# Last up chunk by token groups, and three borders between phases, in a streaming encoder step

## What was changed

1. Latents: the products of the first three tiles are issued in the order in which their x tiles and weight pieces arrive. A weight piece is used for the tiles that are there, and a late tile catches up with the pieces so far.
2. The first projection weights of the prompt attention are loaded at the end of the latents' loads. The first stream's cached keys are loaded during the prompt attention, to other places; at the border only the small row of masks is loaded ahead of the second stream's keys.
3. The first weights of the gated attention are loaded and split during the window attention, and its first two projections are issued at the end of that phase. Its bias sums use other PSUM banks.
4. In a trunk, the last chunk goes by token groups: up products in the order a0 a1 b0 b1 a2 b2, and convolution, gate and split for each group of 384 tokens by itself. Two tiles, not four, have their two earlier chunks summed ahead, and the pairs of PSUM banks turn by three. The transposes for the next layer begin after tile 4, not 3, and other banks take the last ones. The gain for the normalisation is loaded one step later, and the last down weights lie in other places, which are free only when five of the six up products are done.

```diff
...
             arrive(lambda t: sp.dma_start(c.XM[:, t, :], A["xT"][t]).then_inc(xld[t], 16),
                    lambda k: sp.dma_start(raw(k), A["w_lat"][k]).then_inc(wld[k], 16))
+            sp.dma_start(M.wk[:], A["w_uk"][0:2].rearrange("h p s n -> p s h n")).then_inc(M.wl, 16)
+            sp.dma_start(M.wq[:], A["w_uq"][0:2].rearrange("h p s n -> p h s n")).then_inc(M.wl, 16)
             sp.dma_start(nrm[:], A["lat_norm"].partition_broadcast(P)).then_inc(ld, 16)
...
-            pe.wait_ge(xlo, HEAD)
-            for k in range(KD):
+            came = []
+
+            def with_x(t):
+                pe.wait_ge(xlo, t + 1)
+                for k in came:
+                    tile(t, k)
+                if t == HEAD - 1:
+                    for k in came:
+                        kpe(0, k)
+
+            def with_w(k):
                 pe.wait_ge((wlp, wlv)[k % 2], k // 2 + 1)
-                for t in range(HEAD):
+                tiles = {0: 1, 1: 1, 2: 2, 3: 2, 4: 2}.get(k, HEAD)
+                for t in range(tiles):
                     last = tile(t, k)
                     if k == KD - 1:
                         last.then_inc(prj, 1)
-                last = kpe(0, k)
+                if tiles == HEAD:
+                    last = kpe(0, k)
+                came.append(k)
+                return last
+
+            pe.wait_ge(xlo, 1)
+            for k in range(KD):
+                last = with_w(k)
+                if k in (1, 4):
+                    with_x(1 + k // 4)
             last.then_inc(kp, 1)
...
                 h = slice(2 * r, 2 * r + 2)
-                if r:
-                    sp.wait_ge(pa, index(r - 1, "q", 1, 2) + 1)
+                sp.wait_ge(pa, index(r - 1, "q", 1, 2) + 1)
                 sp.dma_start(wk[:], A["w_uk"][h].rearrange("h p s n -> p s h n")).then_inc(wl, 16)
...
-            load(0)
...
+                if r == 1:
+                    cache = A["c_ckvT"][0].rearrange("p q (g n) -> p (q g) n", n=512)
+                    sp.dma_start(c.XM[:, 6:9, 512:], cache[:, 0:3, :]).then_inc(M.kl[0], 16)
+                    sp.dma_start(M.cache_end[:], cache[:, 3, :]).then_inc(M.kl[0], 16)
+            sp.wait_ge(pd, DVE_BEFORE[-1])
+            sp.dma_start(M.T[64:96, 0:PAST], A["c_kpeT"][0]).then_inc(M.kl[0], 16)
...
-    cacheT = [c.XM[:, 4 * b:4 * b + 4, 512:] for b in range(2)]
+    cacheT = [[c.XM[:, 6 + n, 512:] for n in range(3)] + [M.cache_end[:]], [c.XM[:, n, 512:] for n in range(4)]]
...
-            for b in range(NB):
+            sp.dma_start(M.KT[96:97, 0:NB * P], A["mla_own"]).then_inc(ol_, 16)
+            for b in range(1, NB):
                 if b >= 2:
                     sp.wait_ge(sc, b - 1)
-                sp.dma_start(cacheT[b % 2], A["c_ckvT"][b].rearrange("p q (g n) -> p (q g) n", n=512)).then_inc(kl[b % 2], 16)
+                cache = A["c_ckvT"][b].rearrange("p q (g n) -> p (q g) n", n=512)
+                if b % 2:
+                    sp.dma_start(c.XM[:, 0:4, 512:], cache).then_inc(kl[1], 16)
+                else:
+                    sp.dma_start(c.XM[:, 6:9, 512:], cache[:, 0:3, :]).then_inc(kl[0], 16)
+                    sp.dma_start(M.cache_end[:], cache[:, 3, :]).then_inc(kl[0], 16)
                 sp.dma_start(kpeT[b % 2][64:96, 0:PAST], A["c_kpeT"][b]).then_inc(kl[b % 2], 16)
-                if b == 0:
-                    sp.dma_start(M.KT[96:97, 0:NB * P], A["mla_own"]).then_inc(ol_, 16)
...
+        w, prj = G.w, G.prj
+        c.sb("gla_w_place", [P, w.size // 4 + 8])
+    BEGUN = 0 if ret else 2
+    bank = lambda n: (n if ret else n + 1) % 2
...
-                if s < TILES:
+                if BEGUN <= s < TILES:
                     project(s)
...
+                if i == 1:
+                    sp.wait_ge(prj, TILES)
+                    G.w.load(sp, 0)
...
+            def project_gla(t):
+                if t:
+                    pe.wait_ge(suk, len(SUMS))
+                xs = slice(t * P, (t + 1) * P)
+                for k in range(KD):
+                    if t == 0:
+                        G.w.wait(pe, k)
+                    last = mm3(nc, PS[:, 1 - t, 0:384], (c.xTh[:, k, xs], c.xTl[:, k, xs]), (G.w.hi[:, k, :], G.w.lo[:, k, :]), k == 0, k == KD - 1)
+                last.then_inc(G.prj, 1)
...
                     decay_sums()
+                    project_gla(0)
+                    project_gla(1)
...
+                if s > TILES:
+                    if s == TILES + 1:
+                        act.wait_ge(prj, TILES)
+                    G.w.make_hi(act, 0, range(4 * (s - TILES - 1), 4 * (s - TILES)))
...
-    TAIL_AFTER = (0, 1, 2, 4, 5)
-    tail_pair = lambda t: t if t < 4 else (t - 4) % 3
-    f_banks = lambda t: 4 if t >= 4 and t % 2 == 0 else 6
+    tail_pair = lambda t: t % 3
+    f_banks = lambda t: 0 if t in (4, 6, 8) else 6
+    F_AFTER = {4: (0,), 5: (1,), 6: (2,), 7: (3,), 8: (4, 5)}
+    CONVS = 2 * NJ + 4
+    GROUPS = ((0, GRP, GRP), (GRP, 2 * GRP, GRP), (2 * GRP, SEQ, UW - 2 - 2 * GRP))
...
+            def split_gate_group(g):
+                pool.wait_ge(ghd, LAST + g + 1)
+                nc.gpsimd.tensor_tensor(gz[1][g][:], gf[:, g * GRP:(g + 1) * GRP], gz[0][g][:].bitcast(F), ALU.subtract).then_inc(gs, 1)
 
             def step(j, par):
                 halos(j)
@@ -1941,10 +2014,12 @@
             split_gate(0, 0)
             pairs(pool, step)
             halos(LAST)
+            split_gate_group(0)
+            split_down(LAST, None)
+            split_gate_group(1)
...
-                pe.wait_ge(ad, 1 + ADDED + (0 if t < 4 else TAIL_AFTER[t - 4] + 1))
+                pe.wait_ge(ad, 1 + ADDED + max(t - 2, 0))
...
-            up(LAST)
+            for p, (ab, q) in enumerate(ORDER0):
+                if q == 0:
+                    pe.wait_ge(us, 2 * LAST + ab + 1)
+                pe.wait_ge(ur, 6 * LAST + (-2, -1, 1, 2, 0, 5)[p])
+                up_part(ab, q)
             pe.wait_ge(gs, LAST - 1)
             pe.wait_ge(dsp, LAST - 1)
             pe.wait_ge(ur, 6 * NJ)
-            for t in range(4):
-                tail_two(t)
-            pe.wait_ge(gs, LAST + 1)
+            tail_two(0)
+            tail_two(1)
             pe.wait_ge(dsp, LAST + 1)
             for t in range(NT):
-                if t >= 4:
+                if t >= 2:
                     tail_two(t)
                 tail_end(t)
-                if more and t >= 3:
-                    f_t(t - 3)
+                if more:
+                    for f in F_AFTER.get(t, ()):
+                        f_t(f)
             if more:
                 for t in range(NT - 3, NT):
...
+            def centre_group(g):
+                a, _, n = GROUPS[g]
+                if g == 0:
+                    act.wait_ge(gr, LAST)
+                for ab in range(2):
+                    act.wait_ge(ur, 6 * LAST + ((1, 3), (2, 4), (5, 6))[g][ab])
+                    if g == 2:
+                        act.wait_ge(hl, 2 * LAST + ab + 1)
+                    nc.scalar.activation(cv[:, ab, 2 + a:2 + a + n], u[:, ab, 2 + a:2 + a + n], ACT.Identity, bias=cw[:, ab, col4(LAST, 3)],
+                                         scale=cw[:, ab, col4(LAST, 2)]).then_inc(c0, 1)
+
+            def silu_group(g):
+                a, _, n = GROUPS[g]
+                act.wait_ge(cvd, 2 * LAST + 2 * g + 1)
+                nc.scalar.activation(cv[:, 0, 2 + a:2 + a + n], cv[:, 0, 2 + a:2 + a + n], ACT.Silu).then_inc(si, 1)
+
+            def hi_group(g):
+                act.wait_ge(gr, LAST + g + 1)
+                nc.scalar.activation(gz[0][g][:], gf[:, g * GRP:(g + 1) * GRP], ACT.Copy).then_inc(ghd, 1)
...
-            for ab in range(2):
-                act.wait_ge(cvd, 2 * LAST + ab - 1)
-                act.wait_ge(sk, 2 * LAST + ab - 1)
-                for q in range(3):
-                    take(ab, q, 6 * LAST + 3 * ab + q)
-                centre_tap(LAST, ab, 6 * LAST + 3 * ab + 3)
-            hi_down(LAST, None)
-            silu_and_hi(LAST, None)
+            for p, (ab, q) in enumerate(ORDER0):
+                if q == 0:
+                    act.wait_ge(cvd, 2 * LAST + ab - 1)
+                    act.wait_ge(sk, 2 * LAST + ab - 1)
+                take(ab, q, 6 * LAST + p)
+                if p == 2:
+                    centre_group(0)
+                if p == 3:
+                    centre_group(1)
+                    silu_group(0)
+                    hi_group(0)
+                if p == 4:
+                    hi_down(LAST, None)
+                    silu_group(1)
+                    hi_group(1)
+            centre_group(2)
+            silu_group(2)
+            hi_group(2)
...
+            def conv_group(g):
+                a, _, n = GROUPS[g]
+                for ab in range(2):
+                    i = 2 * LAST + 2 * g + ab
+                    out = cv[:, ab, 2 + a:2 + a + n]
+                    dve.wait_ge(c0, i + 1)
```

(107 more changed lines are left out.)

69 lines of the change are left out of this document (35 added, 34 removed).

## The program it belongs to

```python
def even_mixer(...):      # layer 0
    q_lat, kv_lat, kpe_raw, rq, rk, rv, rg = _split(x @ w_in, EVEN_SIZES)
    q_nope, q_pe = mla_queries(q_lat, pos, q_norm, w_uq)
    ckv, kpe = mla_latent_rows(kv_lat, kpe_raw, pos, kv_norm)
    a = mla_prompt(q_nope, q_pe, ckv, kpe, w_ukv)      # or mla_sample, with the cached latents
    r, ret_s = retention(rq, rk, rv, rg, pos, ret_s0, ret_norm)
    out = jnp.concatenate([a, r], -1) @ w_out
def odd_mixer(...):       # layer 1
    gq, gk, gv, gg, ga, sq, sk, sv = _split(x @ w_in, ODD_SIZES)
    y_gla, gla_s = gla(gq, gk, gv, gg, ga, gla_s0, w_a2, b_a, gla_norm)
    a = swa_prompt(q, k, v, sinks_hg)                  # or swa_sample
    out = jnp.concatenate([y_gla, a], -1) @ w_out
def conv_ffn(x, conv_prev, w_up, conv_w, conv_b, w_down):
    u = x @ w_up
    ue = jnp.concatenate([conv_prev, u], 1)            # two earlier frames
    c = conv_b + sum(ue[:, j:j + T] * conv_w[j] for j in range(3))
    a, b = jnp.split(c, 2, axis=-1)
    return (jax.nn.silu(a) * b) @ w_down, ue[:, -2:]
# after each mixer and each conv_ffn: x = layer_norm(DN_ALPHA * x + f, g, b)
```

## The kernel as it stood

| what | value |
|---|---|
| median of the timed runs (lowest, highest) | 3154.3 us (3151.47, 3155.53) |
| the profiled execution's own time | 3158.42 us |
| its span | 3156.7 us |
| TensorE matmul (PE) busy | 2973.2 us, 94% |
| VectorE / ScalarE / GpSimd busy | 1649.6 / 1032.7 / 839.4 us |
| 80 to 120 us: PE busy, granted clock | 29.12 of 40 us, 0.87 |
| 1690 to 1740 us (end of layer 0): PE, GpSimd busy, clock | 32.78, 40.41 of 50 us, 0.79 |
| 1950 to 1980 us (window attention to gated attention): PE busy, clock | 19.83 of 30 us, 0.75 |
| 3100 to 3157 us (the end): PE, VectorE busy, clock | 32.23, 37.63 of 57 us, 0.84 |

### Its profile

The page is one execution under the profiler, slowest core; times in us unless marked ns, Lnnn a source line. Parts: engine busy times, 40 slices in busy tenths (PEclk is TensorE's granted clock), DMA queues, the critical chain, the costliest instruction groups (busy, mean ns, idle before and its releaser), DMA issues. The chain is left out here.

```text
span 3156.7 us, 42325 instructions
## 1 busy us (share of the span) xinstructions
PE 2973.2 (94%) x15759; PEld 2609.2 (83%) x15759; DVE 1649.6 (52%) x2579; ACT 1032.7 (33%) x2001; POOL 839.4 (27%) x700
## 2 busy tenths in 40 slices
PE   8899789998999999999997898998999999999996
PEld 6455457886889999999996897997889999999995
DVE  3466224566545555555555443345445555555555
ACT  4334212233342232223223353334342222322323
POOL 1245211111132233322336000011132223232325
PEclk9999899998999999999998997998999999999998
DMA  2100331113111111111111111113111111111111
GB/s 104 39 8 8 119 135 43 38 38 112 41 59 40 40 40 46 41 47 40 41 40 65 49 35 39 28 42 115 41 52 47 40 40 40 47 41 45 40 40 73
DMA packets 71879, 160.47 MB, mean 51 GB/s; under 512 B 19194, under 2 KB 33675, under 8 KB 70708
## 3 DMA queue, kind: packets, MB, share of 16 engines
q1 hardware_dynamic: 70612, 150.51, 15.1%
q0 software_dynamic: 1152, 8.39, 0.7%
HBM read 144.42 MB, written 15.11 MB: 51 GB/s over the span
## 5 line engine op out<-in xcount | busy, mean ns | idle before, releaser
L124 PE MATMUL psum<-xT_hi,tk_whi 128*128 128x384 f32 x2112 | 711.4, 337 | 2.9 <-POOL tk_wlo L1892 1.6
L125 PE MATMUL psum<-xT_lo,tk_whi 128*128 128x384 f32 x2112 | 710.2, 336 | 0.0
L126 PE MATMUL psum<-xT_hi,tk_wlo 128*128 128x384 f32 x2112 | 710.1, 336 | 0.0
L2272 DVE TENSOR_TENSOR x_or_mix<-x_or_mix,psum 128x512 f32<-128x512 f32 x684 | 466.0, 688 | 220.9 <-PE psum L126 220.6
L124 PEld LDWEIGHTS psum<-xT_hi,tk_whi 128*128 128x128 f32 x2112 | 397.6, 188 | 5.7 <-ACT tk_u L2128 4.2
L125 PEld LDWEIGHTS psum<-xT_lo,tk_whi 128*128 128x128 f32 x2112 | 397.6, 188 | 1.6
L126 PEld LDWEIGHTS psum<-xT_hi,tk_wlo 128*128 128x128 f32 x2112 | 397.4, 188 | 0.0
L2257 DVE SCALAR_TENSOR_TENSOR tk_c<-tk_u,tk_cw,tk_c 128x1168 f32<-128x1168 f32 x88 | 126.1, 1433 | 457.7 <-ACT tk_c L2136 457.7
L124 PE MATMUL psum<-tk_dhi,tk_gh 128*128 128x512 f32 x756 | 295.4, 391 | 4.6 <-DVE x_or_mix L2277 2.9
L126 PE MATMUL psum<-tk_dhi,tk_gl 128*128 128x512 f32 x756 | 295.2, 390 | 0.0
L125 PE MATMUL psum<-tk_dlo,tk_gh 128*128 128x512 f32 x756 | 295.2, 390 | 0.0
(11 more groups left out here) (367 smaller groups left out, 5280.7 us busy)
## 6 DMA issues: line engine op xcount, KB each, us to landing
tk_wraw<-in_w_up SPq DMA_DIRECT2D x88, 512.0 KB, 3.6
tk_draw<-in_w_down SPq DMA_DIRECT2D x44, 512.0 KB, 3.6
x_or_mix<-in_c_ckvT SPq DMA_DIRECT2D x8, 1024.0 KB, 5.7
s_ckv<-in_c_ckv POOLq DMA_DIRECT2D x8, 1024.0 KB, 5.0
retw_raw<-in_w_ret SPq DMA_DIRECT2D x32, 256.0 KB, 3.8
tk_mix_wraw<-in_w_out SPq DMA_DIRECT2D x16, 512.0 KB, 3.6
glaw_raw<-in_w_gla SPq DMA_DIRECT2D x32, 192.0 KB, 3.5
x_or_mix<-in_xT SPq DMA_DIRECT2D x9, 512.0 KB, 9.9
```

Of the source, the lines that this page charges most:

```text
L124: nc.tensor.matmul(out, a[0], b[0], start=first, stop=False)
L125: nc.tensor.matmul(out, a[0], b[1], start=False, stop=False)
L126: return nc.tensor.matmul(out, a[1], b[0], start=False, stop=last)
L2272: nc.vector.tensor_tensor(x, x, PS[:, down_bank(n), :], ALU.add).then_inc(ad, 1)
```

## Measured

The edit hardly moved the run time (-0.38%).

The changed kernel takes 3145.12 us (median of 9 runs, 3142.99 to 3148.78); the kernel before takes 3156.97 us beside it (9 runs, 3150.66 to 3161.21). The ratio is 0.9962, with a 95% interval of 0.9952 to 0.9973: about 12 us faster. The profiled execution took 3143.82 us, with a span of 3142.0 us; the span before was 3156.7 us, so the two traces differ by 14.7 us.

A forecast was written before the change was run, and what follows sets the result against it. TensorE, busy 94% of the span, bounds the kernel, so only its waits can shrink: 4.5 + 5.5 + 4.5 + 7 + 4.5 + 4.5 = 30.5 us, less 3 us given back, for 3127 us (range 3112 to 3141).

The forecast's parts named there:

- the end of layer 0: End of layer 0: the wait of 10.0 us shrinks and GpSimd's norms start earlier, 4.5 us gained.
- The first loads: Start: TensorE starts near 9 us, at the low clock, instead of waiting 14.6 us for the third token tile; 4.5 us.
- the border to the prompt attention: Prompt attention: the wait of 7.4 us for the weights goes, the border itself stays; 5.5 us gained.
- The stream attention: Stream attention: the small load behind the 8.9 us wait stands first but still lands after the border; 4.5 us gained.
- The gated attention: Gated attention: two projections, 9 to 10 us of work, fill the wait of 11.4 us; 7 us gained.
- The last up chunk: Last up chunk: b2 shares a2's bank, so TensorE waits about 1.2 us in each layer.
- the way to the other side: ScalarE's queue waits for VectorE's gate each layer, TensorE's clock drops, borders' gains are lost: about 3163 us; slower 0.03.
- The end of the kernel: Tail at the end: VectorE's adds and norms begin 5.8 us earlier; against b2's wait, 4.5 us gained.

The follow-up runs named there:

- the ring open: The changed kernel with only the splits at layer 0's end moved into the step of their transposes; 3127.38 us, 0.9908 of the old kernel.

## Afterwards

### Why the prediction was wrong

The forecast was 3127 us (3112 to 3141), from five places where TensorE waits: 30.5 us together, of which 3 us were given back. It started from the 3154.3 us on record for the old kernel, so it forecast 27.5 us less. The changed kernel came to 3145.12 us, 12 us less than the 3156.97 us of the old kernel beside it. The direction was right and the size was not.

**The step that failed is the end of layer 0: the wait of 10.0 us for the adds was to shrink and GpSimd's norms to start earlier, for 4.5 us.** The stretch from the first product of layer 0's tail to the first of the window attention grew from 75.4 to 86.5 us instead. The main cause is a ring between TensorE and VectorE that the change closes. It puts the split of a tile's transposes one step further back in VectorE's and ScalarE's queues, behind the add of the following tile; TensorE issues that tile's products behind those same transposes; and the next transposes need the PSUM banks that the split has to free. For three tiles TensorE and VectorE take turns, in rounds of 10.9 to 12.2 us where the old kernel needed 5.0 us a tile. TensorE's clock adds to it: it is busy for 55.28 us in the stretch instead of 49.65 us for the same work, at a mean granted clock of 0.78 instead of 0.82.

With the splits alone moved into the step of their transposes, the changed kernel took 3127.38 us (0.9908 of the old kernel, where it had 0.9962), and the stretch 67.7 us. The old kernel with nothing but that delay of a step in it took 3181.48 us where the old kernel took 3158.32 us. With the transposes moved a tile earlier and the splits left a step behind them, the changed kernel stayed at 3147.91 us.

The prediction had seen the durations of that stretch and not the order. It reasoned that VectorE's chain of adds and norms starts 5.8 us earlier, and it does, by 6.2 us: from the tail's first product to the first add it is 7.1 us instead of 13.3. But it took for granted that an earlier start is passed on. Two index expressions in the changed kernel, one for TensorE and one for the other two engines, say that it isn't.

The other steps, by how far one trace leads the other:

- **The first loads (forecast 4.5 us) and the border to the prompt attention (5.5 us): 9.8 us together.** TensorE starts at 8.27 instead of 14.56 us, and of that 5.6 us arrive at the end of the phase (its last transposes start at 78.53 instead of 84.10 us). The border gives 4.3 us; 3.1 us remain of the wait of 7.4 us, and the profile puts them to TensorE's own sequencer.
- **The stream attention (forecast 4.5 us): 5.2 us, from a sum with large parts of both signs.** Its wait fell from 8.9 to 3.5 us, as was argued. Besides, the prompt attention got 5.1 us shorter (from its first product to its last group of products, 92.08 to 334.94 us before, 82.26 to 320.03 us after), and the stream attention 5.3 us longer (122.1 to 127.4 us), though neither has other work. TensorE's busy time moved by as much (217.3 to 211.9 us and 106.8 to 112.1 us), and the granted clock by its sign: on average 0.96 and then 0.99 in the prompt attention, 0.92 and then 0.88 in the stream attention. These parts are no fixed gain of the change: in the traces of the two other kernels with the same code up to there, the step gave 3.4 and 2.3 us. Why the clock differs is open.
- **The gated attention (forecast 7 us): 9.6 us** from the start of the window attention to the output projection, 416.7 instead of 426.3 us. Two projections, 10.1 us of work, stand ahead of the wait now, and 7.0 us of waiting remain behind them. This size is uncertain too: the same code took 418.7 and 422.7 us in the two other traces, and the old code 423.1 us in its second one.
- **The last up chunk (forecast a loss of 1.2 us a layer): a loss of 3.3 us a layer** (from layer 0's last loop of down products to the tail, 63.2 before and 66.5 us after). The up products come in the order a0 a1 b0 b1 a2 b2 (a and b are the chunk's halves, 0 to 2 its token groups). The prediction named the bank that b2 takes from a2; that wait is 0.64 us. The larger one, 2.13 us, is at b0, which takes the bank of a0 after two products, not three, and ScalarE comes to empty it late, since it first waits for VectorE's gate of the chunk before. That is the way to the other side that the prediction had named, ScalarE's one queue held up by VectorE's gate; it came, but small, and did not cost the gains of the borders. It is read from the rows and no run tests it.
- **The end of the kernel (forecast 4.5 us after that loss): 3.0 us.** From the first product of layer 1's tail to the end of the span it is 55.8 instead of 62.0 us, 6.3 us less before rounding, and 3.3 us of that go to the up chunk. The chain of adds and norms is passed on whole there, since no transposes follow in the last layer: there is no ring to close.

With the ring open, the profiled span is 3126.2 us, 30.5 us under the old one, which is the forecast's sum before it gave 3 us back. In that trace the first loads and the border give 10.3 us (forecast 10), the stream attention 3.4 (4.5), the end of layer 0 with its last up chunk 4.8 (4.5), the gated attention 7.6 (7), and the end with its last up chunk 4.4 (4.5). So close a match is luck in part, as the same code differs by up to 6 us from trace to trace in one phase (416.7 to 422.7 us above).

The timeline of ScalarE in the changed kernel, from 1626 to 1660 us, has the cause of the wait at b0 in it: the copy of the previous chunk's gate starts after 4.49 us of waiting, and only then are a0 and a1 taken out of their banks.

```profile
1638.82 1.16 ACT L2227 ACTIVATE tk_gh<-tk_g 128x1152 fp32r<-128x1152 f32 x1 [4.49 <-DVE tk_g L2404]
1639.89 0.85 ACT L2210 ACTIVATE tk_u<-psum 128x384 f32<-128x384 f32 x2
```

And in the timeline of TensorE from 1636 to 1645 us, the first product of b0:

```profile
1640.51 0.41 PE L128 MATMUL psum<-xT_hi,tk_whi 128*128 128x384 f32 x1 [2.13 <-ACT tk_u L2210]
```

### What to carry to other kernels

When two engines hand a tile back and forth over one buffer, write down for each of them what stands ahead of the hand-over in its own queue, and follow it round. If the release of the buffer stands behind work that the other engine issues only after it has filled that buffer, every tile costs the whole round, here 11 us instead of 5, however short the single instructions are. A change that shifts a stage by one step has to shift its partners by the same step; and an earlier start is worth something only where no such ring lies behind it.

### What the runs showed of the hardware

The granted clock moved between runs of the same work. Over the stream attention it was 0.92 in the old kernel (345.8 to 467.9 us) and 0.88 in the changed one (325.5 to 452.9 us), and TensorE's busy time in it grew from 106.8 to 112.1 us for the same 408 matmuls. It moves with the same code too: of the three traces of the changed stream attention one took 124.2 us, at 0.90, and two 127.4 and 127.3 us, at 0.88; the two traces of the old one took 122.1 us each. A difference of a few us in one phase of two traces is therefore not yet the change's. The two levels, 1.2 and 2.4 GHz, are plain in its rows: four products of 512 columns take 3.75 us at 325.51 us of the changed kernel, behind a wait, and 1.96 us at 397.32 us of the old one. The Trainium skill, in "TensorE: Matmul & The Clock Gate", Part 1, says that the engine runs at 1.2 GHz when it has been idle and at 2.4 GHz when busy. The traces agree on that in the ring, where eight transposes take 1.94, 1.94 and 1.71 us behind the three waits of 5.90, 4.34 and 4.34 us, and 1.03 us for the same tiles in the old kernel, where TensorE waits for nothing ahead of them. With the splits moved, the eight of tile 1 took 1.06 us behind a wait of 2.15 us.

VectorE's multiplication in the gate of a token group (128x384) took 0.56 us for the first group and 2.44 us for the second. The second started at 1655.21 us, inside GpSimd's split of the last down weights, which ran from 1654.84 to 1657.24 us. The timeline of the changed kernel's VectorE and then GpSimd around it:

```profile
1655.21 2.44 DVE L2392 TENSOR_TENSOR tk_g<-tk_c 128x384 f32<-128x384 f32 x1 [0.30 <-ACT tk_c L2243]
```

```profile
1654.84 2.40 POOL L1974 TENSOR_TENSOR tk_dlo_last<-tk_draw,tk_dhi_last 128x1024 fp32r<-128x1024 f32 x1 [1.00 <-ACT tk_dhi_last L2205]
```

The Trainium skill, in "SBUF — State Buffer", Terms, says of the ports that VectorE and GpSimd share: "the loser **fully blocks**, it doesn't share bandwidth". The two rows agree in the main, as VectorE ended only behind GpSimd; it ended 0.41 us behind it, less than the 0.56 us that it took for the first group, so they do not show whether it was held for the whole of its work. ScalarE's next copy waited 2.51 us for that multiplication, so small group steps on VectorE should not be placed beside a long GpSimd instruction. Here it cost TensorE nothing: the tail's first product waited 0.84 us for ScalarE, as in the old kernel (0.85 us).
